# Masks written over a tile's own scores, and a re-ordered plan, in a hybrid decoder layer on eight cores

## The edit

The mask is written in place over the tile's own scores, as bf16 at every second half-word of the f32 score buffer, and TensorE reads it from there. `maskb` now takes the counts' dumps alone. The three waits of counts and mask on the turning of the tile before are gone; the first scores of tile t wait for the turning of tile t-2, where they waited for its mask. The plan's needs are changed in the same way. Its thread order, their `yields` and its `BONUS` priorities have other values too, so every engine's order differs. At the start, the four loads of x are issued ahead of the constants and positions, and the second to fourth weight loads wait for the third part of x, where they waited for the second.

```diff
-    BONUS = {"d": 1.5, "i0": 3.0, "lw": 3.0, "mx": -1.5, "q0": -0.7}
+    BONUS = {"d": 1.5, "fin": -0.7, "i0": 3.0, "i2": 3.0, "kt": 0.7, "lw": 3.0, "mk": 3.0, "mx": -1.5, "pa": -0.7, "q0": -0.7, "q3": 1.5}
...
-                    need += [("i2", t), ("kt", c)] + ([("mk", t - 2)] if t >= 2 else [])
+                    need += [("i2", t), ("kt", c)] + ([("mx", t - 2, len(mask_units(t - 2)) - 1)] if t >= 2 else [])
...
-            turned = [("mx", t - 1, len(mask_units(t - 1)) - 1)] if t else []
...
-                    need = [("cn", t, it - 1)] if it else [("br", t, 1)] + turned
+                    need = [("cn", t, it - 1)] if it else [("br", t, 1)]
...
-            need = [("cn", t, NIT - 1) if t >= 2 else ("br", t, 0)] + turned
+            need = [("cn", t, NIT - 1) if t >= 2 else ("br", t, 0)]
...
-    makers = [mix_q, mix_pool, merge_early, ffn_norm, ffn, search, mix_in, attend_qk, merge, scores, attend_pv, mask_turn]
+    makers = [mix_q, merge_early, attend_pv, mask_turn, mix_pool, mix_in, ffn_norm, ffn, attend_qk, merge, search, scores]
-    yields = [0.0, 0.0, 0.0, 0.0, 0.3, 0.1, 0.0, 0.0, 0.0, 0.0, 0.1, 0.1]
+    yields = [0.0, 0.0, 0.1, 0.1, 0.3, 0.0, 0.0, 0.3, 0.0, 0.0, 0.6, 0.0]
...
+        mask = [v.bitcast(BF16).rearrange("p (k b) -> p k b", b=2)[:, :, 0] for v in sc]
...
-  tr = e.transpose(..., in_=maskb[:, jj * 128:(jj + 1) * 128], identity=ident)
+  tr = e.transpose(..., in_=mask[t % 2][:, jj * 128:(jj + 1) * 128], identity=ident)
...
-                    if it == 0:                                   # first count, ScalarE
-                        e.wait_ge(p_mx, MASKS_TO[t - 1])
...
-                            e.wait_ge(v_mk, t - 1)                # first score, VectorE
+                            e.wait_ge(p_mx, MASKS_TO[t - 2])
...
-                    if t:                                         # mask, VectorE
-                        e.wait_ge(p_mx, MASKS_TO[t - 1])
-  e.tensor_scalar(out=maskb[:, 0:span], in0=sc[t % 2][:, 0:span], scalar1=lo, ...)
+  e.tensor_scalar(out=mask[t % 2][:, 0:span], in0=sc[t % 2][:, 0:span], scalar1=lo, ...)
...
-                        e.wait_ge(d_x[1], 16)                     # weight load 1, GpSimd
+                        e.wait_ge(d_x[2], 16)
...
+            for i in range(4):
+                e.dma_start(out=x_part(0, 0, 2 * i, 2), in_=x_d[...]).then_inc(d_x[i], 16)
             e.dma_start(out=cst, in_=cst_d).then_inc(d_cst, 16)
             e.dma_start(out=posi, in_=pos_d).then_inc(d_pos, 16)
-            for i in range(4):
-                e.dma_start(out=x_part(0, 0, 2 * i, 2), in_=x_d[...]).then_inc(d_x[i], 16)
```

More of the change, by code:

```diff
@@ L845, in tensor @@
                     for jj in range(g0, g1):
-                        tr = e.transpose(out=bank_bf(b)[:, (jj - g0) * 128:(jj - g0 + 1) * 128], in_=maskb[:, jj * 128:(jj + 1) * 128], identity=ident)
+                        tr = e.transpose(out=bank_bf(b)[:, (jj - g0) * 128:(jj - g0 + 1) * 128], in_=mask[t % 2][:, jj * 128:(jj + 1) * 128], identity=ident)
                     tr.then_inc(p_mx, 1)
@@ L1376, in vector @@
                     e.wait_ge(v_c, marks["lo"])
-                    if t:
-                        e.wait_ge(p_mx, MASKS_TO[t - 1])
-                    e.tensor_scalar(out=maskb[:, 0:span], in0=sc[t % 2][:, 0:span], scalar1=lo, scalar2=None, op0=ALU.is_ge).then_inc(v_mk, 1)
+                    e.tensor_scalar(out=mask[t % 2][:, 0:span], in0=sc[t % 2][:, 0:span], scalar1=lo, scalar2=None, op0=ALU.is_ge).then_inc(v_mk, 1)
                 elif kind == "qk":
@@ L1566, in sync @@
         def sync(e):
+            for i in range(4):
+                e.dma_start(out=x_part(0, 0, 2 * i, 2), in_=x_d[:, 0, 1024 * i:1024 * i + 1024]).then_inc(d_x[i], 16)
             e.dma_start(out=cst, in_=cst_d).then_inc(d_cst, 16)
             e.dma_start(out=posi, in_=pos_d).then_inc(d_pos, 16)
-            for i in range(4):
-                e.dma_start(out=x_part(0, 0, 2 * i, 2), in_=x_d[:, 0, 1024 * i:1024 * i + 1024]).then_inc(d_x[i], 16)
             for step in PLAN["sp"]:
```

## The computation

```python
x = x + 0.5 * swiglu(rms_norm(x, g1), w1, w3, w2)
...
# per block of 128 queries
dots  = einsum('bqhd,bsd->bqhs', qi_block, ki)                 # 8 index heads
score = einsum('bqhs,bqh->bqs', relu(dots), wi_block) * scale
score = where(causal, score, -inf)
_, sel = top_k(score, 256)
p = softmax(where(valid, q . k[sel], -inf)); y = p @ v[sel]
...
x = x + merged @ w_out
x = x + 0.5 * swiglu(rms_norm(x, g2), u1, u3, u2)
```

## The kernel as it stood

| what | before |
|---|---|
| time, median of 3 | 1693.28 us (1692.3 to 1693.89) |
| the profiled execution's own time | 1691.2 us |
| its span on the slowest core, core 2 | 1689.6 us |
| spans of the 8 cores | 1677.4 to 1689.6 us |
| mean granted TensorE clock, by core | 0.969 to 0.976 |
| busy: TensorE matmul | 1512.3 us (90%) |
| busy: VectorE | 1060.5 us (63%) |
| busy: ScalarE | 956.4 us (57%) |
| busy: GpSimd | 540.6 us (32%) |
| chain that ended last, by engine | PE 42%; ACT 18%; DVE 18%; issue 12%; DMA 5% |

### Its profile

The page is one execution under the profiler, slowest core; times in us unless marked ns, Lnnn a source line. Parts: engine busy times, 40 slices in busy tenths (PEclk is TensorE's granted clock), DMA queues, the critical chain, the costliest instruction groups (busy, mean ns, idle before and its releaser), DMA issues.

```text
span 1689.6 us, 26057 instructions; the slowest of 8 cores (1677.4 to 1689.6 us)
## 1 busy us (share of the span) xinstructions
PE 1512.3 (90%) x7128; PEld 646.2 (38%) x7128; DVE 1060.5 (63%) x1668; ACT 956.4 (57%) x1759; POOL 540.6 (32%) x689
## 2 busy tenths in 40 slices
PE   3988888898999989889998999889887899996999
PEld 1433433343434434333343344333333343333344
DVE  2412478758767776887787757997858756642221
ACT  1121356654766876565778875678785857741110
POOL 1133354434523434634234122452203411005110
PEclk9999999999999999999999999999997999998899
DMA  5999957796879778469984777487774596675697
GB/s 111 149 181 175 186 98 119 121 196 113 139 119 154 137 127 162 75 120 165 178 145 77 127 149 132 74 129 121 134 137 94 87 146 111 99 132 119 104 151 157
DMA packets 63068, 221.71 MB, mean 131 GB/s; under 512 B 7120, under 2 KB 7376, under 8 KB 62928
## 3 DMA queue, kind: packets, MB, share of 16 engines
q0 software_dynamic: 53424, 186.34, 68.2%
q1 hardware_dynamic: 9504, 33.70, 5.9%
HBM read 389.55 MB, written 16.78 MB: 240 GB/s over the span
## 4 chain that ended last, share of the span: by engine, by line
PE 42%; ACT 18%; DVE 18%; issue 12%; DMA 5%; POOL 3%; DVEq 1%; ACTq 1%; SPq 0%; POOLq 0%
PE pp L736 10%; PE pp L720 9%; PE pp L708 9%; ACT maskb L1046 8%; PE pp L881 4%; DVE sc L1326 4%; DVE maskb L1360 3%; ACT R L1037 2%; PE pp L868 2%; DMA fw<-ffn_up 2%; POOL nacc L1484 2%; DMA xs<-x 2%; PE pp L903 2%; ACT sm L1048 2%; DMA fw<-ffn_down 2%
## 5 line engine op out<-in xcount | busy, mean ns | idle before, releaser
L708 PE MATMUL pp<-hT,fw 128*128 128x512 bf16 x1408 | 351.9, 387 | 28.4 <-DVE hT L1172 11.9
L720 PE MATMUL pp<-hT,fw 128*128 128x512 bf16 x1408 | 351.2, 387 | 0.5 <-DVE th L1176 0.4
L736 PE MATMUL pp<-gT,fw 128*128 128x512 bf16 x1408 | 331.5, 386 | 14.7 <-DMA fw<-ffn_down 9.4
L1451 POOL DMA_DIRECT2D fw<-ffn_up x176 | 98.2, 558 | 475.3 <-PE pp L720 390.6
L1037 ACT ACTIVATE R<-pp,wabs 128x512 f32<-128x512 f32 (+3 forms) x320 | 187.4, 622 | 93.7 <-DVE sc L1326 57.7
L1326 DVE SCALAR_TENSOR_TENSOR sc<-R,wsgn,sc 128x512 f32<-128x512 f32 (+3 forms) x280 | 220.9, 805 | 24.6 <-ACT R L1037 11.5
L1046 ACT ACTIVATE maskb<-sc,sm 128x384 bf16<-128x384 f32 (+13 forms) x154 | 201.3, 1307 | 57.0 <-DVE sm L1366 53.1
L708 PEld LDWEIGHTS pp<-hT,fw 128*128 128x128 bf16 x1408 | 131.4, 99 | 198.7 <-issue 59.1
L736 PEld LDWEIGHTS pp<-gT,fw 128*128 128x128 bf16 x1408 | 134.1, 99 | 186.4 <-issue 41.8
L720 PEld LDWEIGHTS pp<-hT,fw 128*128 128x128 bf16 x1408 | 134.1, 99 | 169.0 <-issue 27.8
L956 ACT ACTIVATE th<-pp 128x512 f32<-128x512 f32 x118 | 70.1, 594 | 169.5 <-PE pp L708 169.1
(11 more groups left out here) (184 smaller groups left out, 2053.9 us busy)
## 6 DMA issues: line engine op xcount, KB each, us to landing
fw<-ffn_up POOLq DMA_DIRECT2D x176, 512.0 KB, 6.4
fw<-ffn_down POOLq DMA_DIRECT2D x88, 512.0 KB, 6.5
mw<-mix_w POOLq DMA_DIRECT2D x46, 512.0 KB, 7.5
mw<-mix_w POOLq DMA_DIRECT2D x56, 384.0 KB, 6.5
xs<-x SPq DMA_DIRECT2D x32, 512.0 KB, 11.1
x<-xs SPq DMA_DIRECT2D x16, 512.0 KB, 7.0
out<-xs SPq DMA_DIRECT2D x16, 512.0 KB, 5.9
mw<-mix_w POOLq DMA_DIRECT2D x4, 400.0 KB, 5.1
```

What stands on the lines that cost most here:

```text
L708: mm = e.matmul(bank(b), lhsT=wv[:, c, :], rhs=hT[:, c, :], start=c == 0, stop=c == 7)
L720: mm = e.matmul(bank(b), lhsT=wv[:, c, :], rhs=hT[:, c, :], start=c == 0, stop=c == 7)
L736: mm = e.matmul(bank(b), lhsT=fslot[i % FW_SLOTS][:, q % 16 * 128:q % 16 * 128 + 128], rhs=gT[:, f, :], start=f == 0, stop=f == 21)
L1451: e.dma_start(out=fslot[i % FW_SLOTS], in_=up_d[k][:, 2048 * j:2048 * j + 2048]).then_inc(d_fw[i % FW_SLOTS], 16)
```

## Timing with the edit

New time over old: 1.0119, so slower.

The changed kernel took 1714.61 us (median of 5), the kernel before 1693.89 us beside it: a ratio of 1.0119 with a 95% interval of 1.0106 to 1.0133, so it is 1.2% slower. Executions in which one die ran at a lower clock are left out of the ratios, and of the time given for the longer counts alone; the other medians take in every execution.

The account below looks back on a forecast made before the run. TensorE was busy 1512 of 1690 us, so at most its 178 us of idle time, and what the granted clock costs, could be won. The sum was 1693 - 4 (start) - 9 (holes) = 1680 us, range 1658 to 1700.

Parts of the forecast that it names:

- The wait for the turning is hidden in the order: Mixing stretch: none of the longest waits shown ends in the mask's turning; any gain comes from the new order.
- The moved costs are small: 16 mask writes of 786 ns, if doubled, add 13 us to VectorE; 136 weight loads of 98 ns stay hidden.
- 4 us from the start: Ahead of TensorE's first matmul: x issued first, three weight loads held back; 0.9 us plus just over half of 5.6.
- 9 us from filling holes: Two middle slices, TensorE idle 6.6 and 11.6 us: search t may pass attention of t-2; half of 18 us won.
- The other side: Scores wait for the turning two tiles back: one more hole, 11.6 us idle plus about 8 of clock; slower, chance 0.22.

Follow-up runs that it names:

- the longer counts alone: The kernel before with only the counts' dumps written to the low halves of the tile's own scores, order and waits untouched: 1737.1 us, for 1689.77 before.

## Looking back

### Why the prediction was wrong

The forecast was 1680 us, 13 us faster; measured was 1714.61 against 1693.89 us, 1.2% slower.

**The main cause is the order that the planner made from the new needs and priorities: it leaves TensorE idle for longer.** On the average of the six cores with complete records the span grew by 24.1 us, 15.8 of them idle time of TensorE; the other 8.3 are busy time, the same matmuls at a mean granted clock of 0.966 for 0.972. Two parts of the cost were measured. The new priorities put alone into the kernel before cost 0.56% (interval 0.29 to 0.84%), some 9 us. Freeing the search in the plan, so that its counts need not follow the turning (the transposing by TensorE) of the mask of the tile before, costs about 11 us more: with that one need put back, and everything else of the change left in, the kernel took 1700.3 us (0.51% over before) in place of 1714.6 (1.19%), and on the average of those cores all of the difference is idle time of TensorE. The effects don't add: with the old priorities the moved wait of the scores alone cost 2.5%, and the whole change 2.3%. Why the freed order leaves TensorE idle some 13 us longer than the held one stays open; it is not the wait ahead of feed-forward matmuls, which on one core is 56.7 us with the search held and 57.2 with it freed.

The planner's own modelled clock pointed this way ahead of any run. As `make_plan` of each kernel computes it, TensorE's last step ends at 1649.5 us before and at 1657.0 for the change, 7.5 us later; with the search held back it ends at 1648.1, and with the moved wait alone at 1668.5. It understates the losses, has the held kernel level with the one before and puts the priorities alone (1658.4) behind the whole change; but the gain that was forecast is not in it.

Point by point:

- *The wait for the turning is hidden in the order, so the gain must come from the order.* Right. Two kernels with the same plan, one with shared buffer and waits, the other with masks in place, no such waits and the earlier start, took 1733.0 and 1726.4 us (medians; the ratios' intervals overlap). Of these 6.5 us about 3 are the earlier start, so the engines' own waits were worth a few us at most.
- *The moved costs are small.* Right. The mask write went from a median of 786 to 852 ns, the weight load of the turning stayed at 98 ns.
- *4 us from the start.* The size was near: the first feed-forward matmul began 3 us earlier (27.69 us for 30.65 on the same core). It doesn't show in the end time of the change, which is 21 us later.
- *9 us from filling holes between 1225 and 1309 us, since the search may run ahead.* This step failed, and with it the idea that the re-ordering costs nothing elsewhere: the new priorities had no term. The freed search cost about 11 us in place of winning 9, and the priorities cost some 9 us. The first slice did fill (38.8 busy us for 35.4), the second stayed at 31.4 busy us and a clock of 0.76 for 0.74, and idle time came back ahead of feed-forward matmuls elsewhere: 57.2 us for 43.6 on one core, and already 55.2 with the priorities alone. The searches of tiles 2 to 15 did fall from 932 to 726 us in sum, but in this order the freedom is not what shortened them: they took 725 us with the search held in the plan and 740 with the priorities alone. They are shorter because the scores that start them come later. Before, tile 10's scores began at 791.8 us, while the search of tile 9 stood back for the turning of tile 8 (to 824 us); after, they began at 859 us, behind the mask of tile 9. So the waiting moved into the gaps between searches, which rose from 287 to 524 us, 476 of them with the priorities alone; freeing the search adds to the gaps (496 with it held) and takes nothing from the searches. The chain of both did not get shorter (1219 us from the second to the last mask before, 1250 after, 1221 with the search held).
- *The other side: scores now wait for the turning, one more hole, 1709 us.* Near in time, but by luck. The scores do start later, but VectorE does not stall for the turning (ahead of the scores' first writes it stood 7.5 us in all on one core, every time for ScalarE): in the tile looked at they begin 46 us after it, where the order puts them. Put alone at the old priorities the moved wait cost 43 us, far over the one hole that was counted; with the new priorities it cost nothing that shows, and the loss came from the freed search and the priorities, which this rival doesn't name. A slower kernel had been given 0.22.

### What to carry to other kernels

Where a planner makes the order, a change of needs or priorities is a new order of the whole kernel, and a need taken away can lengthen it: forecast a loss as readily as a gain, and count a hole as won only with the step that will fill it. Look first at the planner's own modelled end, which here was already later. To learn what a buffer or a wait is worth in itself, time two kernels that have the same order. A chain that gets shorter is no gain where its waiting only moves: here the searches became 206 us shorter in sum and the gaps between them 237 us longer.

### What the runs showed of the hardware

The dump of a count became longer when it was written as bf16 at every second half-word over its own f32 input: 1307 to 1655 ns on ScalarE (27% more), 1477 to 1611 ns on VectorE (9%); the mask, written so, 786 to 852 ns (8%, medians). Stride and overlap with the input weren't separated. The Trainium skill, in "SBUF — State Buffer", section "SBUF: two separate sides", under "Door 1: The DMA port swizzle", says that one can stride for free up to 8 elements in bf16. Here a stride of two, together with writing over the input, was not free on either engine; as the two weren't separated, no run here shows whether the stride alone would be.

The last row above is from the run of the longer counts on VectorE:

```profile
L1361 DVE TENSOR_SCALAR_CACHE_REDUCE sc<-sc,sm 128x384 bf16<-128x384 f32 (+13 forms) x70 | 112.8, 1611 | 109.7 <-ACT sm L1051 109.6
```

At a fixed order those 154 and 70 longer counts, 63 us together, cost 47 us of the kernel's time: the searches lie mostly on the path, although freeing them didn't help.
